# RWKV-7 stage: 128x128 block-diagonal chunks against stacked 64x64 blocks

**Profiler page.** The page is one execution under the profiler, slowest core; times in us unless marked ns, Lnnn a source line. Parts: engine busy times, 40 slices in busy tenths (PEclk is TensorE's granted clock), DMA queues, the critical chain, the costliest instruction groups (busy, mean ns, idle before and its releaser), DMA issues. The chain is left out here.

```text
span 3187.8 us, 38729 instructions
## 1 busy us (share of the span) xinstructions
PE 2740.1 (86%) x13653; PEld 2179.1 (68%) x13654; DVE 1711.9 (54%) x2071; ACT 1236.1 (39%) x1548; POOL 70.1 (2%) x84
## 2 busy tenths in 40 slices
PE   6967598899996798657877999999899999989986
PEld 5855494588783486447736877778777787877765
DVE  2257762432333223777344977879444587934445
ACT  2234220222231223442103867768333476833341
POOL 2000000000000000000000000000000010000001
PEclk8976697899997899568786999999999999989998
DMA  3200001233222021000015978979555497954541
GB/s 98 80 14 1 1 28 40 73 99 99 80 99 99 6 93 40 1 1 1 28 40 188 368 279 339 339 280 394 192 182 185 160 356 289 394 180 161 185 162 57
DMA packets 251703, 454.94 MB, mean 143 GB/s; under 512 B 26778, under 2 KB 95606, under 8 KB 250870
## 3 DMA queue, kind: packets, MB, share of 16 engines
q1 hardware_dynamic: 240134, 444.43, 39.0%
q0 software_dynamic: 1440, 5.24, 0.4%
q10 hardware_dynamic: 9808, 1.11, 0.3%
HBM read 443.41 MB, written 7.34 MB: 141 GB/s over the span
## 5 line engine op out<-in xcount | busy, mean ns | idle before, releaser
L2394 DVE TENSOR_TENSOR experts_w_lo<-expert_raw,experts_w_hi 128x1024 fp32r<-128x1024 f32 x672 | 788.9, 1221 | 188.3 <-ACT experts_w_hi L2201 174.8
L2201 ACT ACTIVATE experts_w_hi<-expert_raw 128x1024 fp32r<-128x1024 f32 x672 | 688.1, 1057 | 328.6 <-PE bank L1953 307.2
L1951 PE MATMUL bank<-experts_w_hi,experts_xg_hi 128*128 128x512 f32 x1120 | 457.0, 408 | 80.1 <-DVE experts_w_lo L2394 53.1
L1952 PE MATMUL bank<-experts_w_lo,experts_xg_hi 128*128 128x512 f32 x1120 | 446.8, 399 | 0.0
L1953 PE MATMUL bank<-experts_w_hi,experts_xg_lo 128*128 128x512 f32 x1120 | 445.9, 398 | 0.0
L1951 PEld LDWEIGHTS bank<-experts_w_hi,experts_xg_hi 128*128 128x128 f32 x1120 | 216.8, 194 | 139.1 <-DVE experts_w_lo L2394 62.0
L1953 PEld LDWEIGHTS bank<-experts_w_hi,experts_xg_lo 128*128 128x128 f32 x1120 | 216.5, 193 | 47.5
L1952 PEld LDWEIGHTS bank<-experts_w_lo,experts_xg_hi 128*128 128x128 f32 x1120 | 217.3, 194 | 43.4
L1951 PE MATMUL bank<-experts_w_hi,experts_hT_hi 128*128 128x512 f32 x560 | 220.7, 394 | 3.7 <-DVE experts_hT_lo L2410 3.7
L1953 PE MATMUL bank<-experts_w_hi,experts_hT_lo 128*128 128x512 f32 x560 | 218.8, 391 | 0.0
L1952 PE MATMUL bank<-experts_w_lo,experts_hT_hi 128*128 128x512 f32 x560 | 218.5, 390 | 0.0
(11 more groups left out here) (463 smaller groups left out, 3940.7 us busy)
## 6 DMA issues: line engine op xcount, KB each, us to landing
expert_raw<-moe_w_gate_in SPq DMA_DIRECT2D x112, 1024.0 KB, 7.8
expert_raw<-moe_w_up_in SPq DMA_DIRECT2D x112, 1024.0 KB, 8.6
expert_raw<-moe_w_down_in SPq DMA_DIRECT2D x112, 1024.0 KB, 8.6
ahead<-w_in_in SPq DMA_DIRECT2D x22, 1024.0 KB, 5.0
dense_raw<-ffn_w_gate_in SPq DMA_DIRECT2D x22, 512.0 KB, 3.9
dense_raw<-ffn_w_up_in SPq DMA_DIRECT2D x22, 512.0 KB, 3.9
dense_raw<-ffn_w_down_in SPq DMA_DIRECT2D x22, 512.0 KB, 3.3
ahead<-w_out_in SPq DMA_DIRECT2D x8, 512.0 KB, 6.1
```

The costliest lines, as they stand in the source:

```text
L1951: mm(o, x_hi, w_hi[:, s, cols], start=start, stop=False)
L1952: mm(o, x_hi, w_lo[:, s, cols], start=False, stop=False)
L2201: f(w_hi[:, j % PARTS, :], raw[:, j // 2, (j % 2) * HP:(j % 2 + 1) * HP], ACT.Copy).then_inc(hi_ready, 1)
L2394: tt(w_lo[:, j % PARTS, :], raw[:, j // 2, (j % 2) * HP:(j % 2 + 1) * HP], w_hi[:, j % PARTS, :].bitcast(F32), ALU.subtract).then_inc(lo_r ...
```

**Old kernel.**

| what | before |
|---|---|
| time, median of 3 runs (lowest, highest) | 3192.86 us (3190.49, 3203.86) |
| the profiled execution: its time, its span | 3190.03 us, 3187.8 us |
| TensorE busy, share of the span | 2740.1 us, 86% |
| VectorE busy | 1711.9 us, 54% |
| ScalarE busy | 1236.1 us, 39% |
| mean granted TensorE clock, as a part of full speed | 0.896 |
| RWKV stage of layer 0 | 348.4 to 525.2 us |
| RWKV stage of layer 1 | 1428.5 to 1601.2 us |

**Reference program.**

```python
def rwkv7_recurrence(r, log_w, k, v, a, b):
    '''S_t = S_{t-1} diag(w_t) + (S_{t-1} a_t) b_t^T + v_t k_t^T ; y_t = S_t r_t.'''
...
    kk = heads(k * k_k)
    kk = kk / jnp.maximum(jnp.sqrt(jnp.sum(jnp.square(kk), axis=-1, keepdims=True)), 1e-12)
...
    y = rwkv7_recurrence(r_h, heads(log_decay), k_h, v_h, -kk, kk * a_h)
    mu_y = jnp.mean(y, axis=-1, keepdims=True)
    var_y = jnp.mean(jnp.square(y - mu_y), axis=-1, keepdims=True)
    y = ((y - mu_y) * lax.rsqrt(var_y + RWKV_GN_EPS)).reshape(bsz, seq, GROUP_WIDTH) * lnx_w + lnx_b
    bonus = jnp.sum(r_h * k_h * r_k, axis=-1, keepdims=True) * v_h
    y = y + bonus.reshape(bsz, seq, GROUP_WIDTH)
    return y * g, v_layer
```

**Modification.**

- The 64x64 diagonal blocks are stored stacked: even chunks in partitions 0 to 63, odd ones in 64 to 127, 64 columns each. A head has 4 x 64 columns, and a PSUM bank or an instruction of VectorE and ScalarE takes two heads.
- Each product of an inverse level is 16 matmuls of 64x64 weights and 64 columns for two heads, alternating between two diagonal quarters of the array. Before it was 4 matmuls of 128x128 weights and 128 columns for each head.
- The products inside chunks use the same quarters, four at a time, and one mask instruction covers 1024 elements per partition.
- The outputs inside chunks (`within`) are placed between the first four steps of the chain. After the chain, only the products of the states remain.
- The values are multiplied by (identity - head mean) where they were transposed before, so the outputs come out centred, and the pass that centred them goes.
- Square root and VectorE's reciprocal become ScalarE's Ln and Exp with scale -0.5, in both places. Part of the last arithmetic (gain, bias, bonus, gate) moves ahead of the chain.
- GpSimd builds the 64-wide masks and the centring matrix at the start. `a_prod` no longer uses the buffer `ahead`, so the load of the output weights no longer waits in the stage.

```diff
...
+        rhs, oz = sb("rhs", P, HEADS, NT, P), sb("oz", P, HEADS, NT, P)
...
+        a_prod, r_prod = sb("a_prod", P, HEADS, 2, GW), sb("r_prod", P, HEADS, 2, GW)
+        ab, ak, rb, rk = (x[:, :, n, :] for x in (a_prod, r_prod) for n in range(2))
+        inv, invT, part, w1 = sb("inv", P, HEADS, GW), sb("invT", P, HEADS, GW), sb("part", P, HEADS, GW), sb("w1", P, HEADS, GW)
+        before64, upto64, eye64, lower64, centre = sb("before64", P, C), sb("upto64", P, C), sb("eye64", P, C), sb("lower64", P, len(LEVELS) - 1, C), sb("centre", P, P)
...
+        sums, to_act, chain = Ring(st, nc, "sum_bank", S.bank, [0, 1, 2, 3]), Ring(st, nc, "act_bank", S.bank, [4, 5]), Ring(st, nc, "chain_bank", S.bank, [6, 7])
+        products, to_dve = PairRing(st, nc, "product_banks", S.bank, [0, 2]), Ring(st, nc, "dve_bank", S.bank, [0, 1, 2, 3])
+        read_ring = PairRing(st, nc, "read_banks", S.bank, [2])
...
+                def pair_of_heads(ring, j, left, right):
+                    b = ring.fill(pe)
+                    for r in range(2):
+                        for c in range(NT):
+                            for odd in range(2):
+                                h, q, o = 2 * j + r, half(odd), r * GW + c * C
+                                last = mm(b[q, o:o + C], left(h, c)[q, :], right(h, c, odd)[q, :], start=True, stop=True, tile_position=(odd * C, odd * C), skip_group_check=True)
+                    last.then_inc(ring.full, 1)
...
+                        last = mm(b[:, c * P:(c + 1) * P], val[:, j, c * P:(c + 1) * P], centre[:, :], start=True, stop=True)
...
+                    for right in (at, rt):
+                        b = products.fill(pe)
+                        for n, left in enumerate((bt, kt)):
+                            for c in range(NT):
+                                for odd in range(2):
+                                    for r in range(2):
+                                        q, o, ts_ = slice(r * HD, (r + 1) * HD), n * GW + c * C, tokens(c, odd)
+                                        last = mm(b[half(odd), r, o:o + C], left[q, j, ts_], right[q, j, ts_], start=True, stop=True,
+                                                  tile_position=(r * HD, odd * C), skip_group_check=True)
+                        last.then_inc(products.full, 1)
...
+                for j in range(2):
+                    pe.wait_ge(inv_ready, j + 1)
+                    pair_of_heads(to_act, j, block_of(invT), lambda h, c, odd: S.ident[:, half(odd)])
+                for j in range(2):
+                    pe.wait_ge(masked, j + 1)
+                    pair_of_heads(to_act, j, block_of(ak), lambda h, c, odd: v_tok[:, h // 2, c, rows(h)])
+                pe.wait_ge(products.freed, 4)
                 for n, m in enumerate(SIZES):
                     last_size = n == len(SIZES) - 1
...
+                    for j in range(2):
+                        pe.wait_ge(parts, n * 2 + j + 1)
                         if n == 0:
...
+                            pe.wait_ge(inv_at, j + 1)
+                        pair_of_heads(to_act, j, block_of(part), block_of(inv))
+                    for j in range(2):
+                        pe.wait_ge(w1_ready, n * 2 + j + 1)
+                        if n:
+                            pe.wait_ge(invT_at, n * 2 + j - 1)
                         if not last_size:
...
+                            pair_of_heads(to_dve, j, block_of(invT), block_of(w1))
+                        pair_of_heads(to_dve, j, block_of(w1), block_of(invT))
...
+                out = lambda j, r, c2: S.bank[r * HD:(r + 1) * HD, 2 * j + c2 % 2, c2 // 2 * C:(c2 // 2 + 1) * C]
+                def within(c):
+                    for j in range(2):
+                        for left, right, first in ((oz, rb, True), (v_tok, rk, False)):
+                            for odd in range(2):
+                                for r in range(2):
+                                    h = 2 * j + r
+                                    lhs = oz[half(odd), h, c, HD:P] if first else v_tok[half(odd), j, c, rows(h)]
+                                    last = mm(out(j, r, 2 * c + odd), lhs, right[half(odd), h, c * C:(c + 1) * C], start=(first and c == 0), stop=False,
+                                              tile_position=(odd * C, r * HD), skip_group_check=True)
+                    last.then_inc(y_within, 1)
...
+                    if c == 1:
+                        pe.wait_ge(read_ring.freed, 2)
+                    if c <= NT:
+                        within(c - 1)
+                pe.wait_ge(y_within, NT)
                 pe.wait_ge(rr_ready, 2)
                 for j in range(2):
...
+                    pe.wait_ge(state_at, 2 * (NC64 - 1) - 1 + j)
+                    for c2 in range(1, NC64):
                         for r in range(2):
...
+                            q = slice(r * HD, (r + 1) * HD)
+                            last = mm(out(j, r, c2), state[q, j, c2, :], rr[q, j, c2 * C:(c2 + 1) * C], start=False, stop=True,
+                                      tile_position=(r * HD, r * HD), skip_group_check=True)
+                    last.then_inc(y_full, 1)
...
-                    step(f(sq[:, j, :], b, ACT.Sqrt), to_act.freed)
...
+                for j in range(2):
+                    act.wait_ge(floored, j + 1)
+                    step(f(sq[:, j, :], sq[:, j, :], ACT.Ln, scale=RW_LIFT))
+                for j in range(2):
+                    step(f(sq[:, j, :], sq[:, j, :], ACT.Exp, scale=-0.5, bias=S.eps[:, 6:7]), roots)
...
+                    act.wait_ge(y_full, j + 1)
+                    step(f(ysq[:, j, :].rearrange("p (c a n) -> p c a n", a=2, n=C), in_order(S.bank[:, 2 * j:2 * j + 2, 0:GW]), ACT.Square), ysq_ready)
...
+                    step(f(ysq[:, j, :], b, ACT.Ln, bias=S.eps[:, 2:3]), to_act.freed)
+                for j in range(2):
+                    step(f(ysq[:, j, :], ysq[:, j, :], ACT.Exp, scale=-0.5), roots)
...
-                    step(ts(sq[:, j, :], sq[:, j, :], 1e-12, None, ALU.max))
-                    step(v.reciprocal(sq[:, j, :], sq[:, j, :]))
...
+                def part_of(n, j):
+                    step(tt(heads(part, j), heads(ab, j), on_heads(level(SIZES[n])), ALU.mult))
+                for j in range(2):
+                    for to, mask in ((a_prod, before64), (r_prod, upto64)):
+                        b = products.take(dve).rearrange("p r (g n) -> p (r g) n", n=C)
+                        step(tt(to[:, 2 * j:2 * j + 2, :, :].rearrange("p h a (c n) -> p (h a c) n", n=C), b, over(mask[:, :], 4 * NT), ALU.mult), products.freed)
+                        if to is a_prod:
+                            dve.sem_inc(masked, 1)
+                            step(tt(heads(invT, j), heads(ab, j), on_heads(level(1)), ALU.mult))
+                            step(tt(heads(invT, j), heads(invT, j), on_heads(eye64[:, :]), ALU.add), inv_ready)
+                            part_of(0, j)
+                            dve.sem_inc(parts, 1)
...
+                        both = lambda x: x[:, 2 * j:2 * j + 2, :].rearrange("p h n -> p (h n)")
                         if not last_size:
+                            dve.wait_ge(w1_ready, n * 2 + j + 1)
+                            part_of(n + 1, j)
                             b = to_dve.take(dve)
...
+                            step(tt(both(inv), both(inv), b, ALU.add), to_dve.freed)
+                            dve.sem_inc(parts, 1)
                         b = to_dve.take(dve)
...
+                        step(tt(both(invT), both(invT), b, ALU.add), to_dve.freed)
+                        dve.sem_inc(invT_at, 1)
...
-                    step(v.reciprocal(ysq[:, j, :], ysq[:, j, :]))
...
+                    by = lambda x: x[:, j, :].rearrange("p (c a n) -> p c a n", a=2, n=C)
+                    step(tt(by(y), in_order(S.bank[:, 2 * j:2 * j + 2, 0:GW]), by(ysq), ALU.mult))
+                    step(tt(y[:, j, :], y[:, j, :], S.rw_g[:, j, :], ALU.mult))
+                    step(tt(S.mixT[:, 6 + j, :], y[:, j, :], bonus[:, j, :], ALU.add))
```

More of the change, by code:

```diff
@@ L3 @@
 from contextlib import ExitStack
+import math
 F32 = mybir.dt.float32
@@ L33 @@
 RW_MID = -RW_RATE * RW_CHUNK / 2
+RW_LIFT = 2.0 ** 40
 NC64 = T // RW_CHUNK
@@ L317, in _ @@
                 step(g.memset(S.carry64[:, 0:T:RW_CHUNK], 0.0))
-                for c, v in enumerate((LN_EPS, RMS_EPS, GN_EPS, -RW_MID, RW_MID, 1.0)):
+                for c, v in enumerate((LN_EPS, RMS_EPS, GN_EPS, -RW_MID, RW_MID, 1.0, 0.5 * math.log(RW_LIFT))):
                     step(g.memset(S.eps[:, c:c + 1], v))
@@ L1030, in stage_rwkv @@
-        chain = Ring(st, nc, "chain_bank", S.bank, [6, 7])
+        pool_step, act_step, dve_step = sem("pool_step"), sem("act_step"), sem("dve_step")
+        consts64, k_sq, floored, cum_ready, roots, e_ready, prods = (
+            sem("consts64"), sem("k_sq"), sem("floored"), sem("cum_ready"), sem("roots"), sem("e_ready"), sem("prods"))
```

(115 more changed lines are left out.)

83 lines of the change are left out of this document (15 added, 68 removed).

**Predicted.** Almost all of the RWKV stage was taken as bound by TensorE or VectorE waiting in line with it; 12.6 + 13.5 + 3.5 + 31 + 2 - 6, about 56.6 us a layer, 113 in two, gave 3,080 us, between 3,030 and 3,120.

**Outcome.** Change in run time: -4.3%.

| | before | after |
|---|---|---|
| median time (4 runs each) | 3195.78 us | 3057.57 us |
| lowest, highest | 3190.49, 3203.86 us | 3055.01, 3062.84 us |
| ratio after / before | | 0.9572, 95% interval 0.9551 to 0.9593 |
| span of the profiled execution | 3187.8 us | 3055.3 us |
| RWKV stage, layer 0 | 176.8 us | 100.9 us |

The account below looks back on a forecast made before the run.

Parts of the forecast that it names:

- Levels: Inverse levels in the RWKV stage: from 52.6 us to 40 us, the middle of 28 and about 51, saving 12.6 us per layer.
- its own 0.87 us: Levels of the inverse: forecast time of a two-head product (32 instructions), from 28 loads of 64x64 quarters in 0.72 us.
- Front, products and masks: Before the levels, per layer: front saves 3.5 us; masks and first inverse shrink the 31.7 us stretch by about 13.5.
- Outputs between the steps of the chain: Outputs placed between steps of the chain, at a low clock: a cost of about 6 us per layer.
- Outputs after the chain, and the end: Outputs (25.7 us) keep about 3 us after the chain, end (19.7 us) drops to about 11.5: 31 us saved per layer.
- Product of the values: The earlier product of the values in the RWKV stage: 2 us saved per layer.

**Why the prediction was right, and where it was not.**

**Main cause.** The RWKV stage fell from 176.8 to 100.9 us in layer 0. Two thirds of that, 50.0 us, are the levels of the inverse and the outputs, whose small products now run on several quarters of TensorE's array at the same time. A product of the inverse takes 0.94 us for two heads, where it took 0.90 us for one, so the five levels fell from 52.6 to 26.5 us, at nearly the same clock (0.97, then 1.00). The outputs after the chain fell from 25.7 to 1.8 us, and there the clock rose as well, from 0.50 to 1.00. Two runs bear it out. With four matmuls in a row on one quarter the same products took 1.15 us and the levels 5.9 us more. With only the order of the output matmuls changed in the old kernel, so that the two column halves alternate, its outputs took 10.4 us instead of 25.7, and the kernel 3156.76 us instead of 3193.42. The Trainium skill ("TensorE: Matmul & The Clock Gate", part 3, on packing small matmuls) says that matmuls at different tile positions run concurrently and start about 4 ns apart. This trace agrees on the overlap; the partners start 6 or 7 ns apart in some 70% of the levels' records and 22 to 36 ns apart in the rest.

**Total: inside the range, in part by luck.** 3,080 us was forecast, in 3,030 to 3,120; 3057.57 us was measured. The two stages gave 147.3 us, where 113 had been forecast. The unforeseen growth of the expert stage took 17.9 us of that back, and inside a stage misses of 9 to 14 us on either side cancelled in part.

**Levels: right mechanism, wrong size.** The prediction took the middle between a full clock (28 us) and half of it (51 us), since the old outputs had stayed at 0.50 on half the array, and counted 12.6 us. The clock stayed at 1.00, the levels took 26.5 us, and the term was 26.1 us. This is the step that failed most. Its 28 us for the full clock was also loosely worked out: 28 such products at its own 0.87 us are 24.4 us, and they took 0.94 us each, 26.3. The old outputs used one column half at a time; the new products use two diagonal quarters, and so both halves, at once. The Trainium skill ("TensorE: Matmul & The Clock Gate", part 1) says that sustained matmul work lifts the clock; the old outputs don't bear that out for every work, with TensorE busy for 25.68 of 25.7 us at 0.50. In the old kernel with alternating halves, and the same matmuls behind the same chain, the clock did rise during the outputs, in both layers. So the order bears on the clock. That using both halves is the reason is the likeliest reading, but no run separates it from the higher rate of matmuls that comes with it.

**Front, products and masks: half of what was forecast.** 3.5 us were to be saved in the front, up to the first transposes, and 13.5 between them and the levels. Measured were 6.8 us more (27.8 after 21.0) and 14.9 less. The second figure looks right, but the cut between the two moved: in the old kernel the transposes began while VectorE still prepared the second half of the operands. Both together gave 8.1 us, where 17 were forecast. The two reciprocals did go, yet VectorE's last operand was ready only 1.8 us earlier (26.0 us after its first instruction, 27.8 before). The profile shows it waiting 2.58 us for ScalarE's exponentials, which now come after Ln and Exp. And the prediction overlooked a new wait: the transposes, which had followed the second bonus sum directly, now waited until VectorE had read both sums. Moved behind the transposes, it gave back 4 us in each layer and brought the kernel to 3049.08 us. The products themselves run on four quarters, 0.47 us for 32 instructions. Rows of the old kernel (the bonus sum, then the first transpose), and of the new one:

```profile
368.39 0.50 PEld L1046 LDWEIGHTS bank<-rw_w_layer,head_ones 128*128 128x128 f32 x2 [9.74 <-DVE rw_w_layer L1249]
...
369.40 0.23 PEld L1062 LDWEIGHTS bank<-ident,rwkv_e_before 128*128 128x128 f32 x1 [0.52 <-issue]
```

```profile
364.19 0.69 DVE L1286 SCALAR_TENSOR_TENSOR rwkv_e_before<-rwkv_kk,rwkv_e_before 128x512 f32<-128x512 f32 x1 [2.58 <-ACT rwkv_end L1226]
```

**Outputs between the steps of the chain: a cost that did not come.** They were to cost 6 us at a low clock. The chain took 6.0 us with them, at 1.00, and 6.3 us without them before. Put behind the chain, they made the stage 3.6 us longer in each layer, and the bare chain took 5.8 us at 0.50. So they cost 0.2 us where they stand, and the placement is worth 7.2 us in all; most of the outputs' gain is the order of the quarters, which in the old kernel gave 15.3 us by itself. The stretch ahead of the chain fell too, from 12.4 to 8.3 us, which the prediction did not count.

**Outputs after the chain, and the end: right.** 31 us forecast, 33.3 measured (23.9 and 9.4).

**Product of the values: right direction.** 2 us forecast; with the right sides, which the prediction didn't count, 4.0.

**Not foreseen: the expert stage.** It took 17.9 us more in the profiled executions, though no line of it changed. The old kernel, with 38 more instructions at the head of TensorE's program and the same work, showed 1140.0 us for that stage too, and was slower by a ratio of 1.003 (1.0012 to 1.0047). In all eight profiles the stage took 1120.6 to 1128.7 us behind a program of about the old length, and 1137.8 to 1142.9 us behind a longer one. So the length of the program ahead of the loop moves its time, and it can explain most of the 17.9 us. What TensorE waits for there stays open: the waits did not stand at the same place, and their total hardly differs between the changed kernel (23.6 us) and a repeat of the old one (22.5 us).

**What to carry to other kernels.**

Where products fill only part of the array, order them so that neighbours use different quarters, and read the spacing of whole groups in the timeline: it tells at once whether they overlap. Before paying for a low clock in a forecast, look at what the engine did in the stretch that had it, and not only at how much of the array it used. After a ring of banks is regrouped, check what each new wait stands in front of, and compare the parts of the program that the change doesn't touch.

**What the runs showed of the hardware.**

- Two stretches of gap-free matmuls had different clocks: weights of 128 or 64 rows and 64 columns, one column half at a time, 0.50 over 25.7 us, entered at 0.50; diagonal pairs of 64x64 quarters 1.00 over 26.5 us, entered at 1.00. The first with its column halves in turn, entered at 0.50, rose to 1.00 within its 10.4 us, in both layers.
- A chain of small dependent products runs as fast at 0.50 (5.8 us, bare) as at 1.00 with other work between its steps (6.0 us).
- 38 instructions that do nothing, ahead of a loop that starts 1.7 ms later in the program, made the profiled expert stage 11 to 19 us longer (1140.0 us, against 1125.0, 1128.7 and 1120.6 us in three profiles with about the old length).
